# Expert tokens gathered by indirect transfers, and memory products moved to later expert pairs

**Profiler page.** One profiled execution on the slowest core, in us unless ns is written; L12 is line 12 of the kernel. 1 busy time (PEld: TensorE's weight loads), 2 busy tenths in 40 slices (PEclk: granted clock), 3 DMA queues, 4 the chain that ended last, 5 costly groups with the idle time before them and its releaser, 6 DMA issues.

```text
span 3175.8 us, 39278 instructions
## 1 busy us (share of the span) xinstructions
PE 3095.4 (97%) x15592; PEld 2120.9 (67%) x15592; DVE 1462.4 (46%) x2840; ACT 690.5 (22%) x1417; POOL 364.8 (11%) x316
## 2 busy tenths in 40 slices
PE   8999999999999999999999999999989999999998
PEld 2445785444433586866866888857768487588887
DVE  2254653211113656636625554445575564355443
ACT  2041221000002416324121000033371321300000
POOL 4400030000000353110000000001231101100000
PEclk9999999999999999999999999999999999999999
DMA  8241247999997121121222222222202112122221
GB/s 334 103 166 41 80 163 298 407 408 405 410 409 293 54 87 54 47 86 41 86 72 75 80 93 86 102 73 74 93 8 93 60 61 99 54 79 94 80 94 39
DMA packets 120438, 435.27 MB, mean 137 GB/s; under 512 B 13376, under 2 KB 15168, under 8 KB 119616
## 3 DMA queue, kind: packets, MB, share of 16 engines
q1 hardware_dynamic: 114768, 417.91, 34.9%
q10 hardware_dynamic: 5488, 14.84, 1.2%
HBM read 428.50 MB, written 4.19 MB: 136 GB/s over the span
## 4 chain that ended last, share of the span: by engine, by line
PE 91%; DVE 4%; ACT 2%; issue 1%; DMA 1%; DVEq 1%; POOL 0%; ACTq 0%; SPq 0%
PE bank L746 89%; PE bank L1493 1%; ACT arena L1943 1%; DMA ring<-in_stream 1%; DVE arena L2935 1%; DMA h<-in_stream 1%; DVEq L2931 0%; ACT arena L1953 0%; ACT arena L1994 0%; PE bank L1488 0%; DVE arena L2933 0%; PE bank L1438 0%; DVE arena L2518 0%; DVE arena L2963 0%; DVE arena L2475 0%
## 5 line engine op out<-in xcount | busy, mean ns | idle before, releaser
L746 PE MATMUL bank<-arena 128*128 128x256 f32 (+12 forms) x5632 | 947.3, 368 | 35.9 <-ACT arena L1943 17.3
L746 PEld LDWEIGHTS bank<-arena 128*128 128x128 f32 (+4 forms) x5632 | 652.9, 172 | 280.4 <-issue 144.3
L746 PE MATMUL bank<-arena,ring 128*128 128x256 f32 (+2 forms) x1952 | 516.6, 419 | 3.2 <-DVE y L2386 1.8
L746 PE MATMUL bank<-h,ring 128*128 128x256 f32 (+2 forms) x1776 | 512.1, 445 | 1.6 <-issue 1.3
L746 PEld LDWEIGHTS bank<-arena,ring 128*128 128x128 f32 (+1 forms) x1952 | 346.6, 186 | 152.5 <-issue 107.9
L746 PEld LDWEIGHTS bank<-h,ring 128*128 128x128 f32 (+1 forms) x1776 | 325.6, 187 | 149.3 <-issue 113.0
L2227 POOL TENSOR_TENSOR sq<-sq 128x512 f32<-128x512 f32 (+1 forms) x67 | 88.8, 1325 | 1768.9 <-ACT sq L1707 1768.9
L746 PE MATMUL bank<-ring,arena 128*64 128x512 f32 (+2 forms) x1116 | 254.8, 602 | 14.4 <-ACT arena L1726 12.2
L746 PE MATMUL bank<-y,arena 128*128 128x256 f32 (+1 forms) x1100 | 247.3, 381 | 0.0
L746 PEld LDWEIGHTS bank<-y,arena 128*128 128x128 f32 x1100 | 208.5, 190 | 31.1 <-issue 3.0
L746 PE MATMUL bank<-y,ring 128*128 128x256 f32 (+1 forms) x752 | 216.6, 442 | 0.0
(11 more groups left out here) (350 smaller groups left out, 2840.6 us busy)
## 6 DMA issues: line engine op xcount, KB each, us to landing
ring<-in_stream SPq DMA_DIRECT2D x617, 512.0 KB, 5.0
arena<-in_stream SPq DMA_DIRECT2D x108, 512.0 KB, 11.8
h<-in_stream SPq DMA_DIRECT2D x37, 512.0 KB, 10.9
sig<-in_stream SPq DMA_DIRECT2D x17, 512.0 KB, 11.7
sq<-in_stream SPq DMA_DIRECT2D x17, 512.0 KB, 10.9
x<-in_xT ACTq DMA_DIRECT2D x1, 2048.0 KB, 11.8
arena<-memory_kv ACTq DMA_DIRECT2D x4, 512.0 KB, 6.4
outT<-h ACTq DMA_DIRECT2D x8, 256.0 KB, 2.1
```

Of the source, the lines that this page charges most:

```text
L746: ins = pe.matmul(out, lhsT, rhs, start=start, stop=stop, skip_group_check=loose)
```

**Starting point.**

- time, median of 3 runs: 3177.62 us (3177.58 to 3179.21)
- the profiled execution: 3177.64 us, its span 3175.8 us
- PE (TensorE) busy: 3095.4 us, 97% of the span
- DVE (VectorE), ACT (ScalarE), POOL (GpSimd) busy: 46%, 22%, 11%
- chain that ended last, by engine: PE 91%, DVE 4%, ACT 2%, DMA 1%
- stream queue q1: 417.91 MB, 34.9% of 16 DMA engines
- granted TensorE clock, mean: 0.996

**Task.**

```python
T, D, E, CAP = 512, 1024, 16, 64
h = modulate(x, norm2_g, shift, scale)            # T x D
affinity = softmax(h @ w_router)                  # T x E
# expert e: its CAP tokens of highest affinity
xs = h[chosen[e]]                                 # CAP x D
y = (silu(xs @ w_gate_e[e]) * (xs @ w_up_e[e])) @ w_down_e[e]
x = x + gate * scatter(y * affinity of the chosen tokens)
# second block, layer l = 0, 1
kv = rmsnorm(mem, norm_mem[l]) @ w_xkv[l]         # 256 x 1024
```

**Modification.**

- h with tokens on partitions is stored to DRAM (`tokens_d`, 512 x 1024) once it is made.
- TensorE makes the numbers of the chosen tokens of pairs 1 to 7 by small products of `selx` with a column of token numbers (`token_numbers`). GpSimd then starts, for each of these pairs, an indirect transfer of 128 rows of 4 KB into `xs_tok`, a part of `h2k`.
- For pairs 1 to 7 the gather on TensorE becomes eight transposes of `xs_tok`; pair 0 keeps its products with `selx`.
- The memory products move from pairs 0 to 4 to pairs 2 to 6. The values of layer 0 are now made from `hmb`, loaded and normed with layer 0's gain; `hmb` is loaded a second time for layer 1. The loads of positions and `hmb` come after the second silu of pair 0 instead of before the routing, and the rotation tables move by one pair.
- One wait of TensorE on VectorE before the routing (`router_made`) is left out.

```diff
-MEM_PAIRS = (0, 1, 2, 3, 4)
+MEM_PAIRS = (2, 3, 4, 5, 6)
...
+        token = carve(E // 2).bitcast(I32)
+        xs_tok = h2k[:, 0, :]
...
+        tokens_d = nc.dram_tensor("tokens", (T, D), F32, kind="Internal").ap()
...
             def gather(pair, halves=(0, 1)):
                 for half in halves:
-                    if pair:
+                    if pair == 0:
+                        pe.wait_ge(sel_ready, 1)
+                        for k in range(4):
+                            for m in range(TT):
+                                ins = mm(bank[:, half, P * k:P * k + P], h2k[:, m, 512 * half + P * k:512 * half + P * k + P],
+                                         selx[:, m, 0:2, :].rearrange("p e c -> p (e c)"),
+                                         m == 0, m == TT - 1, loose=True)
+                    else:
                         pe.wait_ge(silu_made, 2 * pair - 1 + half)
-                    if half == 0:
-                        pe.wait_ge(sel_ready, 1 if pair == 0 else 1 + TT)
-                    for k in range(4):
-                        for m in range(TT):
-                            ins = mm(bank[:, half, P * k:P * k + P], h2k[:, m, 512 * half + P * k:512 * half + P * k + P],
-                                     selx[:, m, 2 * pair:2 * pair + 2, :].rearrange("p e c -> p (e c)"),
-                                     m == 0, m == TT - 1, loose=True)
+                        pe.wait_ge(xs_landed, 16 * pair)
+                        for k in range(4):
+                            ins = pe.transpose(bank[:, half, P * k:P * k + P],
+                                               xs_tok[:, 512 * half + P * k:512 * half + P * k + P], c_("ident"))
                     ins.then_inc(xs_made, 1)
+
+            def token_numbers():
+
+                b = begin(n1("token"))
+                pe.wait_ge(sel_ready, 1 + TT)
+                for pair in range(1, E // 2):
+                    for m in range(TT):
+                        ins = mm(b[:, pair:pair + 1], selx[:, m, 2 * pair:2 * pair + 2, :].rearrange("p e c -> p (e c)"),
+                                 ce_("token")[:, m:m + 1], m == 0, m == TT - 1, loose=True, free=False)
+                ins.then_inc(made1, 1)
...
                 both(bank[:, 0, :], xs, gate_made)
+                if pair == 0:
+                    token_numbers()
...
-            act.wait_ge(oprod_made, 28)
-            act.dma_start(posi, pos_d).then_inc(loaded_late, 16)
-            act.dma_start(hmb, memT_d).then_inc(loaded_late, 16)
             norm_root("rms_2", 0, D)
...
+            act.drain()
+            act.dma_start(tokens_d.rearrange("(m p) n -> p m n", m=TT), h2k).then_inc(kv_stored, 16)
             take_xs(0)
-            act.wait_ge(kv_stored, 16)
+            act.wait_ge(kv_stored, 32)
...
                 if j < 0:
                     values_out(0)
                     values_out(1)
+                    act.dma_start(hmb, memT_d).then_inc(loaded_late, 16)
                     return
...
                     act.activation(sg[:, half, :], bank[:, half, :], ACT.Silu).then_inc(silu_made, 1)
+                    if pair == 0 and half == 1:
+                        act.dma_start(posi, pos_d).then_inc(loaded_late, 16)
+                        act.dma_start(hmb, memT_d).then_inc(loaded_late, 16)
...
                     pool.wait_ge(sel_ready, 1 + TT)
+                    pool.wait_ge(taken1, ONE["token"] + 1)
+                    pool.wait_ge(kv_stored, 32)
...
+                        if pair < E // 2 - 1:
+                            pool.wait_ge(xs_made, 2 * pair + 2)
+                            pool.indirect_dma_start(xs_tok, None, tokens_d,
+                                                    bass.IndirectOffsetOnAxis(token[:, pair + 1:pair + 2], 0)
+                                                    ).then_inc(xs_landed, 16)
```

More of the change, by code:

```diff
@@ L58 @@
 SLOTS_KEYS = TILES_KEYS // SLOT
-MEM_PAIRS = (0, 1, 2, 3, 4)
+MEM_PAIRS = (2, 3, 4, 5, 6)
 SLOTS_MEM = 4 + 2 * (len(MEM_PAIRS) - 1)
 EXPERT = [entry for pair in range(E // 2) for step in range(6)
-          for entry in ([("memory", pair, i) for i in range(2 if pair else 4)] if step == 2 and pair in MEM_PAIRS else [])
+          for entry in ([("memory", MEM_PAIRS.index(pair), i) for i in range(2 if pair > MEM_PAIRS[0] else 4)]
+                        if step == 2 and pair in MEM_PAIRS else [])
           + [("expert", 6 * pair + step, k) for k in range(8)]]
@@ L109 @@
     ("s6", 2), ("s7", 2), ("g3", 1), ("pm7", 2),
-    ("logits", 1), ("affT", 1), ("slotT", 1)])
+    ("logits", 1), ("affT", 1), ("slotT", 1), ("token", 1)])
 SCORE_BANK = [5 + (ONE["pm7"] + i) % 3 for i in range(2)]
@@ L119 @@
 ONE_FIXED[ONE["logits"]] = 6
+ONE_FIXED[ONE["token"]] = 7
 ROUTER_BANK = 7
@@ L201 @@
 CS1, N_CS1 = columns([("maskf", P), ("maskb", P), ("scan", 768)])
-CSE, N_CSE = columns([("iota", CAP)])
+CSE, N_CSE = columns([("iota", CAP), ("token", TT)])
 PR1, N_PR1 = columns([("ada_b", 48), ("g1", 8), ("g2", 8), ("b_decay", 4), ("gn", 1), ("pool_scale", 4),
@@ L246, in constants @@
     put(ce, CSE, "iota", np.arange(1, CAP + 1)[None, :])
+    put(ce, CSE, "token", np.arange(T).reshape(TT, P).T)
     inv = np.zeros((4, ROWS, COLS), np.float32)
@@ L485, in two_blocks @@
         xg_made = sem("xg_made")
-        x_rooted, router_made = sem("x_rooted"), sem("router_made")
+        x_rooted, xs_landed = sem("x_rooted"), sem("xs_landed")
         gain_made = sem("gain_made")
@@ L1277, in _ @@
             wro = PR1["wrouter"][0]
-            pe.wait_ge(router_made, 2)
             def router(k):
@@ L1381, in memory_values @@
             def memory_values():
+                pe.wait_ge(hmb_made, KD)
                 for k in range(KD):
@@ L1385, in memory_values @@
                     for m in range(2):
-                        ins = mm(bank[:, 6 + m, :], mem0[:, k, P * m:P * m + P], ws, k == 0, k == KD - 1, free=False)
+                        ins = mm(bank[:, 6 + m, :], hmb[:, k, P * m:P * m + P], ws, k == 0, k == KD - 1, free=False)
                         if k == KD - 1:
@@ L1391, in memory_chunk @@
             def memory_chunk(pair):
-                j = pair - 1
-                if pair == 0:
+                j = MEM_PAIRS.index(pair) - 1
+                if j < 0:
                     memory_values()
@@ L1397, in memory_chunk @@
                 if j == 0:
-                    pe.wait_ge(hmb_made, KD)
+                    pe.wait_ge(hmb_made, 2 * KD)
                 if j < 2:
@@ L1448, in _ @@
                 if pair in MEM_PAIRS:
-                    pe.wait_ge(kvb_taken, pair + 2)
+                    pe.wait_ge(kvb_taken, MEM_PAIRS.index(pair) + 2)
+                if pair == 0:
+                    N[0].wait_taken(pe, n1("token"))
                 for half in range(2):
@@ L1872, in memory_out @@
             def memory_out(pair):
-                j = pair - 1
-                if pair == 0:
+                j = MEM_PAIRS.index(pair) - 1
+                if j < 0:
                     values_out(0)
                     values_out(1)
+                    act.dma_start(hmb, memT_d).then_inc(loaded_late, 16)
                     return
-                act.wait_ge(kvb_made, 2 * pair + 2)
+                act.wait_ge(kvb_made, 2 * j + 4)
                 act.wait_ge(kvb_stored[j % 2], 16 + 16 * (j // 2))
@@ L1902, in _ @@
                     take_xs(pair + 1, (1,))
-                if pair < 2:
-                    sines(pair)
+                if pair in (1, 2):
+                    sines(pair - 1)
             act.wait_ge(gain_made, 1)
@@ L2423, in _ @@
             dr()
-            dve.tensor_tensor(wr, wr, amp[:, 2, :].rearrange("p (k e) -> p k e", e=1).to_broadcast([P, KD, 32]), ALU.mult
-                              ).then_inc(router_made, 1)
+            dve.tensor_tensor(wr, wr, amp[:, 2, :].rearrange("p (k e) -> p k e", e=1).to_broadcast([P, KD, 32]), ALU.mult)
             dve.tensor_reduce(shift_sum, shifted_wr.rearrange("p k e -> p e k"), AX.X, ALU.add)
@@ L2429, in _ @@
                             shift_sum[:, 0:E].rearrange("p (m e) -> p m e", m=1).to_broadcast([P, TT, E]))
-            dr().then_inc(router_made, 1)
             dve.memset(SS[:, :, 0, :], 0.0)
@@ L2759, in _ @@
                                   ALU.is_equal).then_inc(sel_ready, 1)
+            take(N, n1("token"), token[:, 1:E // 2], src=N.bank(n1("token"))[:, 1:E // 2])
             posf = y[:, 6, :]
-            dve.wait_ge(loaded_late, 32)
-            dve.tensor_copy(posf, posi)
-            dr()
             TWO_PI = 2 * np.pi
@@ L2813, in _ @@
                         spread(pair - 1)
-                if pair < 2:
-                    angles(pair)
-                if pair == 0:
+                if pair == 1:
                     dve.wait_ge(loaded_late, 32)
-                    norm(lambda k: hmb[:, k, :], lambda k: hmb[:, k, :], lambda k: p1("gmem1", k), 1, KD, MEM, inc=hmb_made)
```

(12 more changed lines are left out.)

**Estimate beforehand.** The weight stream, not TensorE, was taken to set the expert stage's end. Added bytes of 20 us less 7 us of recovered idle transfers made 13 us later, likeliest 3190 us, range 3173 to 3203.

**Effect.** Change in run time: +0.45%.

| | before | after |
|---|---|---|
| median of the runs | 3177.62 us (3175.45 to 3179.21) | 3192.07 us (3189.25 to 3192.84) |
| ratio to before | | 1.0045, 95% interval 1.0033 to 1.0057 |
| span of the profiled execution | 3175.8 us | 3189.4 us |
| PE busy | 3095.4 us | 3084.5 us |
| first product of the last spread | 995.46 us | 1008.77 us |

The change makes the kernel 14.5 us slower. The last line shows where: the expert stage ends 13.3 us later, and the rest of the kernel takes as long as before (2180.6 us of the span against 2180.3). The median and the profiled execution differ by about 1 us in what they say of the loss.

What follows compares the result with a forecast made beforehand.

Steps and rivals of the forecast that it cites:

- TensorE's 45 us: Expert stage, pairs 1 to 7: 6.4 us less TensorE work per pair, 45 us in all, nearly all becoming waits for weights.
- the wait of TensorE for a slot at the stage's very end: At 992.31 us TensorE waits for a ring slot, taken to show its lead is used up just when the stream ends.
- The DMA share of 1.03 for 420 us: Expert stage, 560 to 980 us: transfers look full at 408 GB/s while TensorE is busy 419 of 420 us.
- Bytes in a full queue: Expert stage: seven gathers of 0.52 MB, 3.7 MB, charged at 409 GB/s within 8.2 MB and 20 us of added transfers.
- The store of h: Expert stage: 2.1 MB added to the full queue, part of 8.2 MB charged 20 us, a little less where it fills a gap.
- 7 us of idle transfers: First memory product, where TensorE held the slots: moving the memory products saves 6.3 us of DMA idle time, perhaps 7.
- the token products: Expert stage: a few us of TensorE work, taken off its 45 us saving; no delay of the transfers charged.
- 20 - 7 = 13 us: End of the expert stage: 20 us for added bytes less 7 us of recovered idle time, so 13 us later.
- The strongest other outcome: Expert stage: gathers cost the stream nothing or its lead is larger; only idle time counts, near 3170 us; no chance given.

**Why the prediction was right.**

The kernel takes 3192.07 us where 3190 us were forecast. The main cause of the 14.5 us is that the weight stream, not TensorE, sets the end of the expert stage, and the change puts more bytes among the stream's slots: 3.7 MB of gathered tokens and 2.4 MB of positions and memory, 6.0 MB in all, 14.7 us at the 409 GB/s that all transfers together reach. By 980 us the stream had moved 5.4 MB less than before (194.56 against 199.93 MB from 440 us on), which is 13.1 us, and the stage ended 13.3 us later. A gap in the transfers that the change closes and a new one that it opens cancel.

- *TensorE's 45 us are worth nothing.* The prediction let nearly all the work that TensorE loses turn into waits for weights. This held. With the gather products cut to transposes in the kernel before, and nothing added, it took 3177.77 us against 3177.43 us: all became waits for slots. The change cut the products in the same way, and its weight loads then wait for the stream for 121.6 us. What hid this in the profile before is that PE is busy 97% of the span and heads the chain of waits. The sign that told was the wait of TensorE for a slot at the stage's very end. The DMA share of 1.03 for 420 us alone didn't: with the memory move alone it was 1.03 as well, and there TensorE's own work ended the stage.
- *Bytes in a full queue cost their time.* The prediction charged the gathers at 409 GB/s. This held. Without the seven transfers (3.67 MB) the changed kernel took 3182.70 us, 9.4 us less, where 9.0 us were worked out. The Trainium skill says in "DMA: Bandwidth & Descriptors", section "Issuing engines are not separate DMA queues", that transfers started by different engines run on the same 16 DMA engines and interleave. The trace agrees: all queues together move 409 GB/s from 560 to 980 us with the gathers among them, and 408 GB/s before without them.
- *The store of h costs 5 us.* The prediction charged its 2.1 MB as if the queue were full. This term was too large. The store ran from 485 us on, where transfers had been far from full (119 GB/s from 485 to 495 us before, 307 after). By 510 us the stream was no further behind for it: from 440 us on it had moved 12.81 MB with the store and 12.76 MB before without it. No run took the store away alone. The same figure is 12.67 to 13.06 MB in the kernels without the store and 12.81 to 13.61 MB in those with it, so a cost of some 2 us would not be seen.
- *7 us of idle transfers come back.* The prediction expected the old gap at 520 to 530 us to close and no other to open. The first half held: with the memory move alone, all transfers moved 8.2 MB from 510 to 530 us where they had moved 5.6 MB, which is 6.3 us. (Only one of the two loads of the memory is moved; the other is new. The bytes charged are the same.) But the token products, reckoned at a few us of TensorE's time that don't matter, opened another gap at 510 to 520 us: TensorE is held for 8.31 us, frees no slot, and the full ring stops the stream. At 167 and 162 GB/s instead of 409 that is 3.0 + 3.0 = 6.0 us. Without these products the kernel took 3183.80 us, 8.3 us less, and the gap was gone.

Put together: 14.7 us for the bytes, less 6.3 us for the old gap, plus 6.0 us for the new one, is 14.4 us; measured were 14.5 us by the medians and 13.3 us at the stage's end. The terms are no better known than that: the new gap is 6.0 us by these two windows and 8.3 us by the run without the token products. The forecast of 20 - 7 = 13 us came close partly by luck, because two misjudged terms, the store (5 us that didn't show) and the token products (6 to 8 us that weren't charged), offset each other.

The move of the memory products with its loads, done alone, took 3175.70 us, ratio 0.9994 (0.9985 to 1.0003): the recovered gap makes up for its 5.8 us of bytes. The strongest other outcome, that gathers come at no cost to the stream, which would have ended near 3170 us, fell with the run without transfers.

**What to carry to other kernels.**

Where TensorE and the transfers are both full, ask which of them has no slack at the stage's end: both can be busy all the time, as here, and only a wait at the end or a run tells. Then price a change that trades products for bytes by the bytes; cutting TensorE's work alone, without the new transfers, showed here in one run that it could gain nothing. The store's bytes cost nothing that shows where the transfers would otherwise have stood partly still, so look for such gaps for stores and loads. Small work on TensorE isn't free while it keeps a full ring from being emptied: what mattered here was less its own time than the transfers that stopped meanwhile.

**What the runs showed of the hardware.**

The granted clock of TensorE fell from 2.4 to 1.2 GHz while the engine had work without a break. The windows of the changed kernel during the 56 instructions of one column (columns as above: TensorE, weight loads, VectorE, ScalarE, GpSimd; granted clock, DMA share, GB/s):

```profile
508.00:510.00 2.00, 2.00 (x21) 2.00 (x20) 0.00 (x0) 0.34 (x1) 0.00 (x0) 1.00 1.02 418
510.00:512.00 2.00, 2.00 (x14) 2.00 (x13) 0.00 (x0) 0.00 (x0) 0.00 (x0) 0.62 0.97 387
512.00:514.00 2.00, 2.00 (x11) 2.00 (x11) 0.00 (x0) 0.00 (x0) 0.00 (x0) 0.50 0.08 31
514.00:516.00 2.00, 2.00 (x7) 1.04 (x9) 0.17 (x1) 0.00 (x0) 1.05 (x1) 0.50 0.00 0
516.00:518.00 2.00, 2.00 (x8) 0.60 (x6) 0.00 (x0) 0.00 (x0) 1.81 (x2) 0.67 0.24 47
```

Weight loads were busy 2.00 of 2.00 us when it fell; the full clock came back between 516 and 518 us, with the wide products running since 514.53 us. It fell in the run without the transfers too (0.52 from 510 to 512 us), where these products stayed, and without these products it stayed at 1.00. By contrast, TensorE's short waits for slots, some 0.2 us before each 1.08 us of products through most of the changed kernel's stage, left the clock at 1.00 from 560 to 980 us.
